# Spatial mixing with both weight halves side by side, and carried convolution rows turned once a layer

### What is the reference?

```python
def sgu_mixer(h, w_in, ln_g, ln_b, w_s, b_s, w_out):
    ...
    z = jax.nn.gelu(h @ w_in)
    u, v = jnp.split(z, 2, axis=-1)
    v = layer_norm(v, ln_g, ln_b)
    ...
    w = jnp.where(causal[None], w_s, 0.0)                      # 8 groups of 128 x 128
    mixed = jnp.einsum('gts,bnsgc->bntgc', w, vp) + b_s.T[:, :, None]
    ...
    return (u * mixed) @ w_out, v

def conv_ffn(h, past, norm_g, w_up, conv_w, conv_b, w_down):
    a = rms_norm(h, norm_g) @ w_up                             # 1024 -> 2 * 2816
    a_ext = jnp.concatenate([past.astype(a.dtype), a], axis=1) # past: 2 carried rows
    c = conv_b + sum(conv_w[j] * a_ext[:, j:j + length] for j in range(CONV_W))
    gate, val = jnp.split(c, 2, axis=-1)
    y = (jax.nn.silu(gate) * val) @ w_down
    return y, a_ext[:, -(CONV_W - 1):]
```

### What does the change do?

The mixing: high and low weights stand side by side in one tile (`wt`, `ws`), the high v half multiplies both in one matmul of 256 columns (128 for the samples), and the low v half multiplies the high weights into the first half of the same region. A tile now covers banks 3 to 7, and VectorE adds the two halves: bias and second half first, then the first half.

The carried rows: one transfer of all rows of the layer (six DMAs), six transposes once a layer inside the second up-projection, two ScalarE copies into a table `hal` in SBUF, from which VectorE takes the rows. The state is gathered into 72 columns (two small copies instead of one), turned by one transpose instead of four, and stored by four DMAs instead of two.

```diff
-            wth = sb("wth", [128, GROUPS, 128], f32r, s)
-            wtl = sb("wtl", [128, GROUPS, 128], f32r, s)
-            wsh = sb("wsh", [128, GROUPS, 64], f32r, s)
-            wsl = sb("wsl", [128, GROUPS, 64], f32r, s)
+            wt = sb("wt", [128, GROUPS, 2, 128], f32r, s)
+            ws = sb("ws", [128, GROUPS, 2, 64], f32r, s)
...
                     for t in range(TT):
-                        n = 128 if t < 8 else 64
-                        gi = bass.ds(i, 1)
-                        src = (wth, wtl) if t < 8 else (wsh, wsl)
-                        o = ps[:, 3 + t // 3, (t % 3) * 128:(t % 3) * 128 + n]
-                        for r, (a, w) in enumerate(((vnh, src[0]), (vnh, src[1]), (vnl, src[0]))):
-                            ins = pe.matmul(o, a[:, t, :], w[:, gi, :].rearrange("p o n -> p (o n)"),
-                                            start=r == 0, stop=r == 2)
+                        w, n = (wt, 128) if t < 8 else (ws, 64)
+                        o = ps[:, MIX + t // 2, (t % 2) * 256:(t % 2) * 256 + 2 * n]
+                        pe.matmul(o, vnh[:, t, :], w[:, gi, :, :].rearrange("p o h n -> p (o h n)"),
+                                  start=t % 2 == 0, stop=False, skip_group_check=True)
+                        ins = pe.matmul(o[:, 0:n], vnl[:, t, :], w[:, gi, 0, :].rearrange("p o n -> p (o n)"),
+                                        start=False, stop=True, skip_group_check=True)
...
-                dve.tensor_tensor(out[:, 0:768].rearrange("p (a c n) -> p a c n", a=2, n=128),
-                                  ps[:, b:b + 2, 0:384].rearrange("p a (c n) -> p a c n", n=128),
-                                  g.unsqueeze(1).unsqueeze(1).to_broadcast([128, 2, 3, 128]), add)
...
+                dve.tensor_tensor(long, high[:, :, 1, :], g.unsqueeze(1).to_broadcast([128, 8, 128]), add).then_inc(mix_b, 1)
+                dve.tensor_tensor(short, tail[:, 1], g[:, 0:NT].unsqueeze(1).to_broadcast([128, NB, NT]), add).then_inc(mix_b, 1)
+                dve.wait_ge(mix_b, at(2 * n + 2, 4, i))
+                dve.tensor_tensor(long, long, high[:, :, 0, :], add)
+                dve.tensor_tensor(short, short, tail[:, 0], add).then_inc(free[1], 1)
...
-                def past(c, i=None):
...
-                    for z in range(4):
-                        ins = pe.matmul(ps[:, 6, 16 * z:16 * z + 16], pst[:, z, :], idn[0:16, 0:16], start=True, stop=True)
+                def past():
+                    pe.wait_ge(past_in, 16 * PG * (L + 1))
+                    for g in range(PG):
+                        n = 16 * min(8, 2 * FT - 8 * g)
+                        ins = pe.transpose(ps[:, 6 + g // 4, (g % 4) * 128:(g % 4) * 128 + n], pst[0:n, g, :], idn[0:n, 0:n])
                     ins.then_inc(past_t, 1)
...
-                    for z in range(4):
-                        ins = pe.transpose(ps[0:18, 7, 128 * z:128 * z + 128], stc[:, z, :], idn[:, :])
-                    ins.then_inc(state_t, 1)
+                    pe.transpose(ps[0:72, 7, 0:128], stc[:, :], idn[:, :]).then_inc(state_t, 1)
...
-                up(0, 0, FA, P, inside=lambda: past(0), first=True)
+                up(0, 0, FA, P, first=True)
...
-                up(1, 1, FB, P)
+                up(1, 1, FB, P, inside=past)
+                pe.wait_ge(past_c, L + 1)
...
-                    def edge():
-                        past(1, i)
-                        state(0, i)
-                    up(0, 0, FA + 2, P + 2, 3, i, inside=edge)
+                    up(0, 0, FA + 2, P + 2, 3, i, inside=lambda: state(0, i))
...
-                    dve.tensor_copy(smp[:, :, 0:2], ps[:, 6, col:col + 16].rearrange("p (b r) -> p b r", r=2)).then_inc(halo, 1)
+                    dve.tensor_copy(smp[:, :, 0:2], hal[:, ft, :].rearrange("p o (b r) -> p (o b) r", r=2)).then_inc(halo, 1)
...
-                    dve.tensor_copy(stc[:, 2 * z + q, :].rearrange("p (g n) -> p g n", n=2), last).then_inc(state_c, 1)
+                    dve.tensor_copy(stc[:, 2 * t:2 * t + 2], last[:, 0, :])
+                    dve.tensor_copy(stc[:, 8 + 16 * t:24 + 16 * t].rearrange("p (g n) -> p g n", n=2), last[:, 1:9, :]).then_inc(state_c, 1)
...
+                act.wait_ge(past_t, L + 1)
+                act.activation(hal[:, 0:32, :].rearrange("p t n -> p (t n)"), ps[:, 6, :], ACT.Copy)
+                act.activation(hal[:, 32:2 * FT, :].rearrange("p t n -> p (t n)"), ps[:, 7, 0:16 * (2 * FT - 32)], ACT.Copy).then_inc(past_c, 1)
```

More of the change, by code:

```diff
@@ L19 @@
 FI = FT // 2
+PG = -(-2 * FT // 8)
 NH, NKV, HD = 16, 4, 64
@@ L163, in step_program @@
             rbc = sb("rbc", [128, T], stack=s)
-            stc = sb("stc", [128, 4, 18], stack=s)
-            sto = sb("sto", [18, 4, 128], stack=s)
-            pst = sb("pst", [16, 4, 128], stack=s)
+            stc = sb("stc", [128, 72], stack=s)
+            sto = sb("sto", [72, 128], stack=s)
+            pst = sb("pst", [128, PG, 128], stack=s)
+            hal = sb("hal", [128, 2 * FT, 16], stack=s)
         with ExitStack() as s:
@@ L246, in step_program @@
         ln, vn_hi, vn_lo, v_out = sem("ln"), sem("vn_hi"), sem("vn_lo"), [sem("v_out0"), sem("v_out1")]
-        mixed, gated = sem("mixed"), sem("gated")
+        mixed, mix_b, gated = sem("mixed"), sem("mix_b"), sem("gated")
         g_hi, g_lo, xm_in, xm_used = sem("g_hi"), sem("g_lo"), sem("xm_in"), sem("xm_used")
@@ L258, in step_program @@
         down = sem("down")
-        past_in, past_t, state_c, state_t, state_o, state_out = (
-            sem(n) for n in ("past_in", "past_t", "state_c", "state_t", "state_o", "state_out"))
+        past_in, past_t, past_c, state_c, state_t, state_o, state_out = (
+            sem(n) for n in ("past_in", "past_t", "past_c", "state_c", "state_t", "state_o", "state_out"))
         a_in, rq_sq, rq_ok = sem("a_in"), sem("rq_sq"), sem("rq_ok")
@@ L344, in step_program @@
         x_mov, g_mov = (hh, hl), (gh, gl)
+        MIX = 3
         X_BANK = 5
@@ L378, in attention_loads @@
             sp.wait_ge(w_used, 2 * P_QKV)
-            sp.wait_ge(state_out, 32 * FI)
+            sp.wait_ge(state_out, 64 * FI)
             sp.dma_start(rot[:, :, :, :].rearrange("p a t n -> p (a t n)"), rotary).then_inc(a_in, 16)
@@ L460, in attention_act @@
             act.wait_ge(rq_ok, 1)
-            act.wait_ge(state_out, 32 * FI)
+            act.wait_ge(state_out, 64 * FI)
             qkv_block(0)
@@ L1013, in down_pair @@
                              s, 2, p, m, i)
-                def past(c, i=None):
[L1017 to L1021, removed]
+                def past():
+                    src = state_ffn_conv[L].rearrange("b r (t n) -> t (b r) n", n=128)
+                    for g in range(PG):
+                        n = min(8, 2 * FT - 8 * g)
+                        sp.dma_start(pst[0:16 * n, g, :], src[8 * g:8 * g + n]).then_inc(past_in, 16)
                 up_pair(0, 0, P)
                 up_pair(1, 0, P + 1)
-                past(0)
+                past()
                 with sp.Fori(0, FI - 2) as i:
                     up_pair(0, 1, P + 2, 3, i)
-                    past(1, i)
                     down_pair(0, P + 3, 3, i)
@@ L1031, in ffn_loads @@
                 up_pair(0, FI - 1, P + 3 * FI - 4)
-                past(FI - 1)
                 up_pair(1, FI - 1, P + 3 * FI - 3)
@@ L1046, in _ @@
             sp.wait_ge(smp, 2 * NB * 16)
-            sp.wait_ge(state_out, 2 * 32 * FI)
+            sp.wait_ge(state_out, 2 * 64 * FI)
         @block.gpsimd
@@ L1138, in _ @@
             act.wait_ge(ws_t, 1)
-            act.activation(wth[:, :, :].rearrange("p (a g) n -> p a (g n)", a=2), ps[:, 5:7, :], ACT.Copy).then_inc(wt_hi, 1)
+            act.activation(wt[:, :, 0, :].rearrange("p (a g) n -> p a g n", a=2), ps[:, 5:7, :].rearrange("p a (g n) -> p a g n", n=128), ACT.Copy).then_inc(wt_hi, 1)
             act.wait_ge(vec_t, 1)
@@ L1231, in ffn @@
                 ins.then_inc(rb_sq, 1)
+                hi(act, 0, P + 1)
                 def conv_start(q, c, i=None):
@@ L1262, in state @@
                     act.wait_ge(state_t, at(n + 1, 1, i))
-                    act.activation(sto[:, :, :].rearrange("p z n -> p (z n)"), ps[0:18, 7, :], ACT.Copy).then_inc(state_o, 1)
+                    act.activation(sto[:, :], ps[0:72, 7, 0:128], ACT.Copy).then_inc(state_o, 1)
                     act.wait_ge(state_o, at(n + 1, 1, i))
                     col = bass.ds(at(256 * c, 256, i), 256)
-                    st = sto[:, :, :].rearrange("p (z q) n -> p z (q n)", z=2)
-                    act.dma_start(conv_prompt[L, 0].rearrange("r (z n) -> r z n", z=2)[:, :, col], st[0:2]).then_inc(state_out, 16)
-                    act.dma_start(conv_sample[L].rearrange("b r (z n) -> (b r) z n", z=2)[:, :, col], st[2:18]).then_inc(state_out, 16)
+                    prompt = conv_prompt[L, 0].rearrange("r (z n) -> z r n", z=2)[:, :, col]
+                    sample = conv_sample[L].rearrange("b r (z n) -> z (b r) n", z=2)[:, :, col]
```

(51 more changed lines are left out.)

### Where does the old version spend its time?

How to read it: one execution, slowest core, us unless ns; L and a number is a source line. 1 busy time by engine, 2 the same in 40 slices (tenths; PEclk the granted TensorE clock), 3 DMA queues, 4 the chain that set the end, 5 groups by cost and what they waited for, 6 DMA issues and landing times.

```text
span 2888.0 us, 44609 instructions
## 1 busy us (share of the span) xinstructions
PE 2765.0 (96%) x18002; PEld 2702.8 (94%) x18002; DVE 1500.1 (52%) x2168; ACT 761.8 (26%) x1219; POOL 158.3 (5%) x109
## 2 busy tenths in 40 slices
PE   8999999999999999999999967789999999999998
PEld 8999999998999999999998955479899999999998
DVE  5226666102655555555573299923555555555546
ACT  4112223112222222222233336512322222222221
POOL 0000000110000000000021043201100000000000
PEclk9999999999999999999999977879999999999999
DMA  4111111211111111111111100011111111111112
GB/s 139 38 54 46 40 46 55 63 57 45 41 42 45 45 45 45 45 45 44 41 39 52 36 35 1 20 30 37 38 45 44 39 43 45 45 45 45 45 45 70
DMA packets 192182, 131.10 MB, mean 45 GB/s; under 512 B 6132, under 2 KB 179020, under 8 KB 192076
## 3 DMA queue, kind: packets, MB, share of 16 engines
q1 hardware_dynamic: 181240, 124.26, 14.3%
q10 hardware_dynamic: 10868, 5.79, 0.7%
HBM read 123.85 MB, written 8.15 MB: 46 GB/s over the span
## 4 chain that ended last, share of the span: by engine, by line
PE 90%; DVE 6%; ACT 3%; issue 1%; DMA 0%; DVEq 0%; POOL 0%; SPq 0%; ACTq 0%; POOLq 0%
PE ps L323 71%; PE ps L1734 12%; PE ps L1769 2%; ACT pr L500 1%; PE ps L889 1%; PE ps L1681 1%; PE ps L1815 1%; DVE stt L655 1%; DVE hl L1484 1%; DVE sm L651 1%; PE ps L1788 1%; PE ps L906 0%; ACT sm L491 0%; PE ps L1822 0%; DVE x L1569 0%
## 5 line engine op out<-in xcount | busy, mean ns | idle before, releaser
L323 PE MATMUL ps<-hh,wh 128*128 128x384 f32 (+1 forms) x2688 | 598.8, 331 | 16.4 <-DVE hl L1484 9.1
L323 PE MATMUL ps<-hl,wh 128*128 128x384 f32 (+1 forms) x2688 | 595.2, 329 | 0.0
L323 PE MATMUL ps<-hh,wl 128*128 128x384 f32 (+1 forms) x2688 | 594.8, 329 | 0.0
L302 ACT ACTIVATE wh<-wraw 128x1024 fp32r<-128x1024 f32 x200 | 212.4, 1063 | 1193.0 <-PE ps L323 1056.3
L323 PEld LDWEIGHTS ps<-hh,wh 128*128 128x128 f32 x2688 | 459.7, 189 | 19.8 <-issue 10.8
L323 PEld LDWEIGHTS ps<-hh,wl 128*128 128x128 f32 x2688 | 461.5, 189 | 0.0
L323 PEld LDWEIGHTS ps<-hl,wh 128*128 128x128 f32 x2688 | 461.3, 189 | 0.0
L306 DVE TENSOR_TENSOR wl<-wraw,wh 128x1024 fp32r<-128x1024 f32 x200 | 247.7, 1239 | 390.6 <-ACT wh L302 389.0
L1509 DVE TENSOR_TENSOR a_sb<-ps,rbc 128x768 f32<-128x768 f32 x88 | 84.3, 958 | 556.7 <-PE ps L323 556.6
L1569 DVE TENSOR_TENSOR x<-x,ps 128x768 f32<-128x768 f32 x352 | 237.9, 717 | 99.3 <-PE ps L323 97.9
L1734 PE MATMUL ps<-wh,hh 128*128 128x256 f32 x936 | 267.5, 286 | 9.6 <-DVE x L1569 6.5
(11 more groups left out here) (234 smaller groups left out, 3102.4 us busy)
## 6 DMA issues: line engine op xcount, KB each, us to landing
wraw<-in_ffn_w_up SPq DMA_DIRECT2D x88, 512.0 KB, 3.8
wraw<-in_ffn_w_down SPq DMA_DIRECT2D x44, 512.0 KB, 3.3
wraw<-in_sgu_w_in SPq DMA_DIRECT2D x32, 512.0 KB, 4.5
wraw<-in_sgu_w_out SPq DMA_DIRECT2D x16, 512.0 KB, 4.0
wraw<-in_attn_w_qkv SPq DMA_DIRECT2D x12, 512.0 KB, 3.6
xin<-in_x_prompt SPq DMA_DIRECT2D x8, 512.0 KB, 9.6
xm<-in_x_prompt SPq DMA_DIRECT2D x8, 512.0 KB, 3.7
wraw<-in_attn_w_o SPq DMA_DIRECT2D x8, 512.0 KB, 3.9
```

What stands on the lines that cost most here:

```text
L302: act.activation(wh[:, s, :], wraw[:, s, :], ACT.Copy).then_inc(w_hi, 1)
L323: ins = pe.matmul(ps[:, BANK[area] + c, 0:cn], w[:, s, col:col + 128], mov[part][:, k, c0:c0 + cn], start=start and n == 0, stop=stop and ...
```

### What were the times without the change?

| what | value |
|---|---|
| time, median of 3 runs (range) | 2893.94 us (2893.01 to 2895.33) |
| profiled execution, its own time | 2889.9 us |
| span of its trace, first to last instruction | 2888.0 us |
| PE busy (matmuls) | 2765.0 us, 96% |
| DVE / ACT / POOL busy | 1500.1 / 761.8 / 158.3 us |
| chain that ended last, by engine | PE 90%, DVE 6%, ACT 3%, issue 1% |
| chain, largest lines | L323 71%, L1734 12%, L1769 2% |

### What happened to the run time?

| kernel | median us | range us | runs |
|---|---|---|---|
| before | 2893.48 | 2892.78 to 2895.33 | 4 |
| after | 2851.27 | 2849.79 to 2852.58 | 4 |

What follows compares the result with a forecast made beforehand. The prediction took TensorE to set the end where the change acts. From 2893.9 us it took 14 us for the mixing and 25 us for the edges, giving 2855 us, range 2845 to 2869.

Steps and rivals of the forecast that it cites:

- 0.05 us of slack a tile: Gating unit, VectorE: 2.4 us of slack before; 0.95 goes to the faster TensorE, 1.4 to the added pass, so it just fits.
- strongest way to end slower: Gating unit: TensorE waits some 3 us at every mixing, 48 us against 40 us saved, 2902 us; chance of slower 0.04.
- tiles that do not fit: Gating unit: tiles where VectorE's longer chain is not hidden; 1 us taken off the mixing's 15 us.
- the 14 us of the prediction: Mixing: 18 matmuls instead of 27 save 0.95 us per tile, 15 us over 16 tiles, less 1 us.
- 1.2 us at each of 22 edges: Convolution layers: carried rows 0.99 us and state transposes 0.36 us go, some 0.15 us stays; 26 us saved.
- The two tables: Convolution layers: building the tables of carried rows, six transposes each, gives back about 1.5 us, leaving 25 us.

### Why was the prediction right?

The time moved as forecast: 2855 us was said, 2851.27 measured, and the parts can be told apart.

**What made the kernel faster.** Work that only TensorE did, and did while nothing else could use the time, was taken off it: in the mixing, 27 matmuls a tile became 18, and in the convolution layers the interruptions of the large products fell from 1.51 to 0.10 us, 20 times (two more, with the carried rows alone, are gone). With the mixing change alone the kernel took 2879.91 us, 13.4 less than the 2893.32 beside it; with the table of carried rows alone 2870.14 us, 23.2 less; the rest of the 42.2 us, 5.6, is left for the state's single transpose (by difference, not run alone, and no larger than the spread of those runs). By the rows the mixing gives 12.5 us and the edges 28.9, 41.4 together.

**The mixing pays by the matmul, not by the column.** The prediction read this from a 64-column matmul that took the same 0.11 us step as the 128-column ones (the one ahead of it, at 337.54, took 0.08) and counted 18 x 0.11 = 2.0 us instead of 2.93. The trace after has 1.99 us. With the merged matmul cut into its two halves again, and all else as changed, the kernel took 2865.87 us, 14.6 more, with the steps of 0.11 us back, so the layout in five banks has no visible part in it. That the weight load is what sets the step fits the trace, where the loads start 0.11 us apart, but no run changed the load alone. The Trainium skill, "TensorE: Matmul & The Clock Gate", section "LDWEIGHTS (loading the stationary operand)", gives a load a time in ns of its columns divided by 1.2; by that formula an estimate for 128 columns is 107 ns. The 0.11 us steps agree.

**VectorE's longer chain barely fits.** The added pass was put at 1.4 us and cost 1.32: from the first gating add to the start of the low half 2.66 us before, 3.98 after. The prediction left 0.05 us of slack a tile, that is, next to none, and the trace agrees: the low half of v ends 0.25 us ahead of one mixing and 0.19 ahead of the next, in turn, and where it is 0.19 the first weight load is held up and the mixing takes 2.04 us instead of 1.99. With the first pass done twice, some 1.3 us more, the kernel took 2862.08 us, 10.8 more. So the prediction's strongest way to end slower, TensorE waiting at every mixing for the longer VectorE chain, was real and close. Its price of 48 us took the wait as paid at every mixing; the chain is paid once in two tiles (two mixings take 29.46 us with the pass done twice, 28.20 without), so about half of an excess shows.

**A term the prediction missed.** It took off 1 us for tiles that do not fit. Those are the late ones of 2.04 us and cost about 0.4 us in all. Larger is what it left out: the last gating ends later, nothing hides it, and the product behind it waits for the first low half of the gated rows, 6.7 us instead of 4.5. From the first mixing to the last token tile pass 228.0 us before and 213.4 after, 14.7 won, of which 2.2 are given back there: 12.5 us by the rows. That the 14 us of the prediction and the 13.4 us measured are so close is partly luck.

**The edges were sized too low.** The prediction said 25 us: 1.2 us at each of 22 edges. The difference of medians leaves 42.2 - 13.4 = 28.8 us, and the rows give 28.9: 1.41 us at each of the 20 edges that have both parts, 2.5 in all at the two with carried rows alone, less 1.88 for the tables. The prediction added up the starts of the small matmuls, 0.99 + 0.36, and took off 0.15 for the one that stays. It should have measured from the last large triple to the second one after the edge: the gap before the first small matmul and the slower first triple afterwards also go, and the transpose that stays adds 0.10. The two tables were forecast at 1.5 us. The last edge of each layer, with the state alone, saves nothing: TensorE waits there for a weight split, and the wait grew as the transposes shrank.

### What carries over to other kernels?

When several matmuls use the same stationary operand and each streams few columns, put their moving operands side by side and let another engine add the results: here three steps of 0.11 us became one pair of 0.23. The large products, whose 384 columns already take 0.17 us a matmul, should win nothing from it, though no run tried that. Before paying with a pass on another engine, take that engine's chain from one trigger to the next, count over how many tiles it closes, and look at the end of the stage too, where nothing hides it any more. Price small work between large matmuls by the distance of the large ones on either side, not by the length of the small ones.

### What did the runs show of the hardware?

In the profiled execution of the changed kernel TensorE runs at the lower clock for a short stretch near the end of the first convolution layer, which the kernel before does not have at that place. It had waited 2.56 us for a weight split there; timeline of the changed kernel, and then its windows (busy time of PE, PEld, DVE, ACT and POOL, then the granted clock, DMA share and GB/s):

```profile
1462.82 1.23 PE L323 MATMUL ps<-fh,wh 128*128 128x384 f32 x3 [2.56 <-DVE wl L306]
1463.85 1.11 PE L323 MATMUL ps<-fl,wh 128*128 128x384 f32 x3
```

```profile
1453.00:1457.00 4.00, 4.00 (x26) 4.00 (x25) 3.45 (x5) 0.14 (x1) 0.00 (x0) 1.00 0.00 0
1461.00:1465.00 4.00, 2.18 (x7) 2.21 (x8) 2.81 (x4) 0.46 (x2) 0.00 (x0) 0.73 0.25 75
1465.00:1469.00 4.00, 4.00 (x22) 4.00 (x22) 1.35 (x2) 0.00 (x0) 0.00 (x0) 0.84 0.62 196
```

The granted clock falls from 1.00 to 0.73 and 0.84 in these windows of 4 us, and a triple takes about 1.0 us instead of 0.50, as at 1.2 instead of 2.4 GHz. The kernel before waits 2.23 us at the same place and goes on at 0.58 and 0.50 us a triple. At the end of the second convolution layer it waits 2.24 us, and there its clock falls too. Its windows behind the two waits:

```profile
1488.00:1492.00 4.00, 2.24 (x14) 2.27 (x14) 2.75 (x4) 0.72 (x2) 0.00 (x0) 1.00 0.24 69
2848.00:2852.00 4.00, 4.00 (x17) 4.00 (x16) 0.28 (x1) 0.00 (x0) 0.00 (x0) 0.58 0.04 8
```

The changed kernel falls behind both of its waits of 2.56 us (0.69 in the window 2812 to 2816 us). So the length of the wait alone does not decide: two waits of practically one length, in one trace, were followed by a granted clock of 1.00 and of 0.58. The Trainium skill, "TensorE: Matmul & The Clock Gate", section "What's actually happening", has the engine fall to its lower level after idleness. These traces agree in that the falls shown here come behind waits, but not every wait brings one. It concerns a few microseconds: of the four executions of the changed kernel the two with a mean granted clock of 0.973 have spans of 2848.0 and 2848.2 us, the two with 0.970 have 2850.7 us. The runs of the kernels with one part of the change spread more, by 5 us (mixing alone) and 7 us (table alone), the faster executions again at the higher mean clock. It does not explain the 42 us.
